# Attention probabilities scaled on GpSimd and turned by DMA, with the values stationary, in a fused hybrid mixer layer

### What is the reference?

```python
z = x @ W_in + b_in                     # q | k | v | gate_attn | x_lru | gate_lru
# group A: windows of 192 keys for each chunk of 64 queries, 16 query heads, 4 key heads
s = q @ k.T * HEAD_DIM ** -0.5 - slope * dist
m = maximum(max(s), sink)
e = exp(s - m)
p = e / (sum(e) + exp(sink - m))
o = p @ v
# group B: causal depthwise conv of width 4, then a gated linear recurrence h
u = concat(o * silu(g_attn), h * silu(g_lru))
y = layer_norm(ALPHA * x + u @ W_out)
```

### What does the change do?

- T becomes N: VectorE inverts the sum that ScalarE's exponentials accumulate (the sink is one more column of them), GpSimd scales the four parts of the probabilities into a zero-padded tile, and one DMA from SyncE's queue turns the tile of 128 x 1024 bf16. Two scaled tiles and four turned tiles are kept.
- V takes the values as the stationary side and the turned probabilities as the moving side; its result already stands with channels on partitions, so O has no transposes.
- Scores take two query heads in one 128-wide stationary tile: four matmuls a unit where there were eight. The queries are scaled by 1/8 when they leave PSUM.
- Weight blocks and the second half of the output weights are loaded in pieces of at most 512 elements. GpSimd goes through the order table too, with weight loads placed after the groups that free their buffer.
- The ring of PSUM banks for the projection has four banks instead of three, and the blocks and steps have an order of their own.

```diff
-BLOCKS = ("x0 K0 g0 q0 q1 x1 q2 g1 q3 V x2 K1 q4 g2 x3 q5 q6 g3 x4 q7 a4 g4 x5 a5 a6 g5 x6 a7 a0 g6 x7 a1 g7 a2 a3"
+BLOCKS = ("x0 K0 g0 q0 q1 q2 x1 g1 V q3 x2 K1 q4 g2 x3 q5 g3 q7 x4 q6 g4 a4 x5 a6 a5 g5 x6 a7 a0 g6 x7 a3 a1 g7 a2"
           .split())
...
+RING = (0, 1, 2, 5)
+WPACK = 2048
...
+    nc = bass.Bass("TRN2", target_bir_lowering=False, dynamic_dma_scratch_size=8192)
...
-    P = sb("P", [128, 2, 4, 194], BF16)
+    Pe = sb("Pe", [128, 2, 4, 194], BF16)
+    P = sb("P", [128, 2, 4, 256], BF16)
     PTs_at = place["at"]
-    PTs = sb("PTs", [128, 2, 1024], BF16)
+    PTs = sb("PTs", [128, 4, 8, 128], BF16)
...
             for a in range(2):
-                for gp in range(2):
-                    for h in range(2):
-                        rows = slice(64 * h, 64 * h + 64)
-                        if i < 16:
-                            kt = KT[rows, j, c0 + ko_:c0 + ko_ + nk]
-                        else:
-                            kt = KTs[rows, j, i - 16, :]
-                        ins = e.matmul(PS[64 * gp:64 * gp + c1 - c0, 3 + h, a * 192:a * 192 + nk],
-                                       lhsT=QT[rows, 4 * j + 2 * a + gp, c0:c1], rhs=kt, start=True, stop=True)
+                for h in range(2):
+                    rows = slice(64 * h, 64 * h + 64)
+                    if i < 16:
+                        ins = e.matmul(PS[:, 3 + h, a * 192:a * 192 + nk],
+                                       lhsT=QT[rows, 2 * j + a, i, :, :].rearrange("p g q -> p (g q)"),
+                                       rhs=KT[rows, j, c0 + ko_:c0 + ko_ + nk], start=True, stop=True)
+                    else:
+                        for gp in range(2):
+                            ins = e.matmul(PS[64 * gp:64 * gp + NS, 3 + h, a * 192:a * 192 + nk],
+                                           lhsT=QT[rows, 2 * j + a, 16, gp, NS * (i - 16):NS * (i - 15)], rhs=KTs[rows, j, i - 16, :],
+                                           start=True, stop=True)
             st_mm.on(ins)
...
-        def turn(p, n):
-            j, i = UNITS[p][n]
-            u = PL.unit[(p, n)]
-            ko_, nk = keys_of(p, i)
-            if n == 0:
-                e.wait_ge(c_idb.sem, 16)
-            e.wait_ge(ex_a.sem, u + 1)
-            bank_wait(5)
-            pt = PS[:, 5, :].bitcast(BF16)
-
-            if i >= 16:
-                parts = [(0, 0, 128, 0), (128, 0, NS, 512)]
-            elif i % 2 == 0:
-                parts = [(0, 0, 128, 0), (128, 0, 64, 512)]
-                parts = parts[1:] if ko_ else parts
-            else:
-                parts = [(64, 0, 128, 0), (0, 64, 128, 512)]
-                parts = parts[:1] if ko_ else parts
-            for k0, r0, r1, col in parts:
-                for w in range(4):
-                    ins = e.transpose(pt[r0:r1, col + w * 128:col + (w + 1) * 128], P[:, u % 2, w, k0:k0 + r1 - r0],
-                                      identb[:])
-            tp_mm.on(ins)
-            free[5] = (pc_d, u + 1)
+            free[3] = free[4] = (sb_d, u + 1)
 
         def values(p, n):
             j, i = UNITS[p][n]
             u = PL.unit[(p, n)]
-            ko_, nk = keys_of(p, i)
+            b = 6 + u % 2
             if n == 0:
                 e.wait_ge(v_d.sem, PL.vn[(p, NTILE[p] - 1)])
                 if p == 1:
                     e.wait_ge(cv_in.sem, 32)
-            e.wait_ge(pc_d.sem, u + 1)
-            bank_wait(7)
-
+            e.wait_ge(tr_in[u % 4].sem, 16 * (u // 4 + 1))
+            bank_wait(b)
             if i >= 16:
-                parts = [(Vc[:, i - 16, :, :], 0, 128, 0), (Vn[:, i - 16, :, :], 0, NS, 512)]
-            elif i % 2 == 0:
-                parts = [(V[:, i // 2, :, :], 0, 128, 0), (V[:, i // 2 + 1, :, :], 0, 64, 512)]
-                parts = parts[1:] if ko_ else parts
+                parts = [(0, Vc[:, i - 16, :, :], 128), (1, Vn[:, i - 16, :, :], NS)]
             else:
-                parts = [(V[:, (i + 1) // 2, :, :], 0, 128, 0), (V[:, (i - 1) // 2, :, :], 64, 128, 512)]
-                parts = parts[:1] if ko_ else parts
-            for pi, (vt, r0, r1, col) in enumerate(parts):
-                for w in range(4):
-                    ins = e.matmul(PS[:, 7, w * 65:(w + 1) * 65],
-                                   lhsT=PTs[r0:r1, u % 2, col + w * 128:col + (w + 1) * 128],
-                                   rhs=vt[r0:r1, 2 * j + w // 2, :], start=(pi == 0 and w == 0),
-                                   stop=(pi == len(parts) - 1 and w == 3))
+                parts = [(0, V[:, (i + 1) // 2 - i % 2, :, :], 128), (1, V[:, i // 2 + 1, :, :], 128)]
+                parts = parts[1:] if p == 0 and i < 2 else parts
+            for q, (half, vt, nk) in enumerate(parts):
+                for h in range(2):
+                    ins = e.matmul(PS[64 * h:64 * h + 64, b, 0:256].rearrange("p (a q) -> p a q", a=2),
+                                   lhsT=vt[0:nk, 2 * j + h, :], rhs=PTs[0:nk, u % 4, 4 * h + half:4 * h + half + 3:2, :],
+                                   start=(q == 0), stop=(q == len(parts) - 1))
             pv_mm.on(ins)
-            free[7] = (nm_d, 3 * (u + 1))
-
-        def o_turn(p, n):
-            u = PL.unit[(p, n)]
-            e.wait_ge(nm_d.sem, 3 * (u + 1))
-            bank_wait(6)
-            pt = PS[:, 6, :].bitcast(BF16)
-            for a in range(2):
-                ins = e.transpose(pt[:, a * 128:(a + 1) * 128], osb[:, u % 2, a * 128:(a + 1) * 128], identb[:])
-            ot_mm.on(ins)
-            free[6] = oev_sig(p, n)
+            free[b] = oev_sig(p, n)
 
...
-                ev_a.on(e.activation(out=QT[:, num(blk), lo:hi], in_=src, func=AF.Identity, bias=bia))
+                ev_a.on(e.activation(out=QT[:, num(blk) // 2, lo // 64:hi // 64, num(blk) % 2, :],
+                                     in_=src.rearrange("p (c q) -> p c q", q=64), func=AF.Identity, bias=btq[:, i:i + 1],
+                                     scale=0.125))
...
+            e.wait_ge(tt_d.sem, u + 1)
+            if u >= 2:
+                e.wait_ge(nm_p.sem, u - 1)
             for w in range(4):
-                if w == 0:
-                    e.wait_ge(tt_d.sem, 3 * u + 3)
-                    if u >= 2:
-                        e.wait_ge(tp_mm.sem, u - 1)
-                        e.wait_ge(nm_d.sem, 3 * (u - 1))
-                ins = e.activation(out=P[:, u % 2, w, ko_:ko_ + nk + 1], in_=ssc[:, u % 2, w, ko_:ko_ + nk + 1],
-                                   func=AF.Exp, scale=0.125, bias=negm[:, u % 2, w:w + 1])
+                ins = e.activation(out=Pe[:, u % 2, w, 0:nk + 1], in_=ssc[:, u % 2, w, ko_:ko_ + nk + 1], func=AF.Exp,
+                                   bias=negm[:, u % 2, w:w + 1], accum_out=den[:, u % 2, w:w + 1])
             ex_a.on(ins)
 
         def o_move(p, n):
             j, i = UNITS[p][n]
             c0, c1 = cols_of(i)
-            e.wait_ge(ot_mm.sem, PL.unit[(p, n)] + 1)
+            u = PL.unit[(p, n)]
+            e.wait_ge(pv_mm.sem, u + 1)
             o_a.on(e.copy(out=uT[:, 4 * j:4 * j + 4, c0:c1],
-                          in_=PS[:, 6, :].bitcast(BF16)[:, 0:256].rearrange("p (g q) -> p g q", g=4)[:, :, 0:c1 - c0]))
+                          in_=PS[:, 6 + u % 2, 0:256].rearrange("p (g q) -> p g q", g=4)[:, :, 0:c1 - c0]))
 
...
-        def normed(p, n):
-            j, i = UNITS[p][n]
+            e.wait_ge(sb_d.sem, k)
+            k = mx_d.on(e.tensor_reduce(out=nmx[:, u % 2, :], in_=here, axis=AX.X, op=ALU.max, negate=True))
+            e.wait_ge(mx_d.sem, k)
+            tt_d.on(e.tensor_tensor(out=negm[:, u % 2, :], in0=nmx[:, u % 2, :], in1=nsk[:, 4 * j:4 * j + 4], op=ALU.min))
+
+        def inverted(p, n):
             u = PL.unit[(p, n)]
-            ko_, nk = keys_of(p, i)
-            ov = PS[:, 7, 0:260].rearrange("p (w d) -> p w d", w=4)
-            e.wait_ge(pv_mm.sem, u + 1)
-            k = nm_d.on(e.tensor_tensor(out=den[:, u % 2, :], in0=ov[:, :, 64], in1=P[:, u % 2, :, ko_ + nk], op=ALU.add))
-            e.wait_ge(nm_d.sem, k)
-            k = nm_d.on(e.reciprocal(out=rinv[:, u % 2, :], in_=den[:, u % 2, :]))
-            e.wait_ge(nm_d.sem, k)
+            e.wait_ge(ex_a.sem, u + 1)
             if u >= 2:
-                e.wait_ge(ot_mm.sem, u - 1)
-            nm_d.on(e.tensor_tensor(out=osb[:, u % 2, :].rearrange("p (a h d) -> p h a d", a=2, h=2),
-                                    in0=ov[:, :, 0:64].rearrange("p (h a) d -> p h a d", h=2),
-                                    in1=rinv[:, u % 2, :].rearrange("p (h a) -> p h a", h=2).unsqueeze(3)
-                                    .to_broadcast([128, 2, 2, 64]), op=ALU.mult))
-
-        def p_move(p, n):
-            u = PL.unit[(p, n)]
-            e.wait_ge(tp_mm.sem, u + 1)
-            if u >= 2:
-                e.wait_ge(pv_mm.sem, u - 1)
-            if p == 1 and n < 2:
-                e.wait_ge(v_out.sem, 16 * 3)
```

(132 more changed lines are left out.)

38 lines of the change are left out of this document (10 added, 28 removed).

### What did one profiled run look like?

The page is one execution under the profiler, slowest core; times in us unless marked ns, Lnnn a source line. Parts: engine busy times, 40 slices in busy tenths (PEclk is TensorE's granted clock), DMA queues, the critical chain, the costliest instruction groups (busy, mean ns, idle before and its releaser), DMA issues.

```text
span 951.0 us, 17346 instructions; the slowest of 8 cores (941.4 to 951.0 us)
## 1 busy us (share of the span) xinstructions
PE 890.6 (94%) x5928; PEld 480.9 (51%) x5928; DVE 614.3 (65%) x1154; ACT 463.5 (49%) x818; POOL 71.0 (7%) x137
## 2 busy tenths in 40 slices
PE   4789999999999897999999999999999997999993
PEld 1234655554544443444556766666666654444441
DVE  1026678878888832656705488888889897155656
ACT  0056566866767811222245559485767865021221
POOL 9000001000000040000020000000000000000000
PEclk9999999999999998999999999999999999999997
DMA  9998065633333269998585222333233222964323
GB/s 122 160 188 144 4 110 90 111 64 57 59 67 63 39 125 218 246 227 230 169 162 94 46 34 51 68 46 63 43 57 65 45 45 45 196 258 175 150 86 111
DMA packets 27070, 103.07 MB, mean 108 GB/s; under 512 B 4188, under 2 KB 7388, under 8 KB 20648
## 3 DMA queue, kind: packets, MB, share of 16 engines
q0 software_dynamic: 19920, 60.33, 39.3%
q1 hardware_dynamic: 7064, 41.62, 12.6%
HBM read 144.53 MB, written 18.14 MB: 171 GB/s over the span
## 4 chain that ended last, share of the span: by engine, by line
PE 71%; DVE 10%; DMA 8%; issue 6%; POOL 2%; ACT 2%; DVEq 1%; ACTq 0%; POOLq 0%; SPq 0%
PE p_PS L523 37%; PE p_PS L689 22%; DMA s_wb<-win 5%; PE p_PS L642 3%; PE p_PS L536 3%; DMA s_woA<-wouta 3%; PE p_PS L668 2%; PE p_PS L617 2%; DVE s_nmx L1028 1%; DVE s_ssc L1023 1%; DVE s_yy L1156 1%; DVE s_gA L910 1%; DVE s_PTs L1057 1%; POOL s_w L1203 1%; POOL s_xT L1200 1%
## 5 line engine op out<-in xcount | busy, mean ns | idle before, releaser
L523 PE MATMUL p_PS<-s_xT,s_wb 128*128 128x512 bf16 (+2 forms) x2528 | 465.7, 341 | 4.2 <-DMA s_wb<-win 2.8
L523 PEld LDWEIGHTS p_PS<-s_xT,s_wb 128*128 128x128 bf16 x2528 | 240.3, 98 | 195.3 <-issue 11.5
L888 ACT ACTIVATE p_PS<-s_yy,s_lnst 128x2048 f32<-128x2048 f32 (+1 forms) x17 | 33.5, 1972 | 217.3 <-DVE s_lnst L1181 217.3
L689 PE MATMUL p_PS<-s_woA,s_uT 128*128 128x512 bf16 (+1 forms) x544 | 129.5, 385 | 4.1 <-DMA s_woA<-wouta 4.1
L689 PE MATMUL p_PS<-s_woB,s_uT 128*128 128x512 bf16 (+1 forms) x544 | 127.7, 382 | 3.7 <-ACT p_PS L888 2.7
L1173 DVE SCALAR_TENSOR_TENSOR s_yy<-s_yy,p_PS 128x512 f32<-128x512 f32 (+1 forms) x68 | 44.9, 683 | 115.4 <-PE p_PS L689 84.0
L857 ACT ACTIVATE s_P<-s_ssc,s_negm 128x193 bf16<-128x193 f32 (+3 forms) x272 | 99.9, 443 | 26.1 <-DVE s_osb L1045 25.7
L689 PEld LDWEIGHTS p_PS<-s_woA,s_uT 128*128 128x128 bf16 (+1 forms) x544 | 54.2, 100 | 70.6 <-issue 8.9
L689 PEld LDWEIGHTS p_PS<-s_woB,s_uT 128*128 128x128 bf16 (+1 forms) x544 | 53.7, 99 | 69.1 <-issue 7.1
L1196 POOL DMA_DIRECT2D s_wb<-win x62 | 33.0, 541 | 654.7 <-PE p_PS L523 644.0
L798 ACT ACTIVATE s_tA<-p_PS,s_bth 128x512 f32<-128x512 f32 (+2 forms) x80 | 48.7, 609 | 47.4 <-PE p_PS L523 33.8
(11 more groups left out here) (133 smaller groups left out, 859.6 us busy)
## 6 DMA issues: line engine op xcount, KB each, us to landing
s_wb<-win POOLq DMA_DIRECT2D x62, 512.0 KB, 5.7
s_yy<-xp SPq DMA_DIRECT2D x16, 1024.0 KB, 10.6
yp<-s_yy SPq DMA_DIRECT2D x15, 1024.0 KB, 4.5
s_woA<-wouta POOLq DMA_DIRECT2D x8, 1024.0 KB, 16.2
s_xT<-xt POOLq DMA_DIRECT2D x16, 272.0 KB, 69.7
s_xT<-xt POOLq DMA_DIRECT2D x16, 256.0 KB, 18.6
s_woB<-woutb POOLq DMA_DIRECT2D x4, 1024.0 KB, 12.9
s_w<-w POOLq DMA_DIRECT2D x16, 128.0 KB, 17.0
```

The lines of the kernel that those rows point to most:

```text
L523: ins = e.matmul(PS[:, b, 0:hi - lo], lhsT=wpart(p, i, k), rhs=xT[:, k, lo:hi], start=(k == 0), stop=(k == 15))
L689: ins = e.matmul(PS[0:nr, b, :], lhsT=uT[:, k, t * 128:t * 128 + nr], rhs=rhs, start=(k == 8), stop=(k == 7))
```

### How fast was the old version?

| what | before |
|---|---|
| median of 3 runs | 952.69 us |
| profiled execution, its own time | 952.03 us |
| span of its slowest core | 951.0 us |
| TensorE busy | 890.6 us (94%) |
| VectorE busy | 614.3 us (65%) |
| ScalarE busy | 463.5 us (49%) |
| GpSimd busy | 71.0 us (7%) |
| wait of TensorE for the first columns of x | 19.5 us |
| one weight block, issue to landing | 5.7 us (median of 62) |

### What was predicted before the run?

TensorE was taken to bound the kernel where the change acts. From 952.7 us, 83 us of transposes, scores and values come off, giving 870 us; 12 us for new waits make 882 us, range 862 to 922 us (8 in 10).

### Faster or slower?

Slower: a run takes 1.4% more time than it did.

The changed kernel takes 966.79 us (median of 10 runs, 957.63 to 976.32) against 952.52 us for the kernel before (10 runs): 1.0136 times the time, 95% interval [1.0111, 1.0161]. It is slower by about 1.4%, where 7% less was forecast. In some executions of both kernels and of the experiments, a few cores show a lower granted clock than the rest over a long stretch; where the text names undisturbed cores, it leaves out those with such a stretch.

The account below looks back on a forecast made before the run.

Parts of the forecast that it names:

- That is 83 us, all on TensorE.: Attention on TensorE: transposes, scores and values together were to save 83 us, from 952.7 to 870 us.
- 67.7 us for the transposes: TensorE in attention: eight transposes of a unit (48.6 us in all) and two of its result (19.1 us) go away.
- the forecast's rate: Transposes of the probabilities on TensorE: removing all eight of a unit was counted at 48.6 us in all.
- 11 us for the scores: Scores on TensorE: 512 matmuls cost 22.7 us; half as many of the same 192 columns save about 11 us.
- if pairs still overlap: Condition on the scores' gain: about 11 us if pairs of matmuls still overlap, nothing if they don't.
- 4 us for the values: Values on TensorE: from about 0.52 to 0.45 us a unit with four streams of 256 columns, about 4 us gained.
- I add 12 us.: Allowance against the gain: 12 us for late weights, late tiles and the end of each pass, giving 882 us.
- A plain store of 256 KB lands in 3.0 us: DMA of the probabilities: a plain store's 3.0 us was set beside one unit in 9 us, 68 in 620 us.
- is mostly hidden: DMA turns between scaling and values: at some 5 us each they are mostly hidden, with several halves of a group between.
- The strongest way to the other side: DMA queue: turns holding it 10 us each take 680 us for 68; about 1013 us. Slower by over 2%: 0.12.
- The mechanism that the forecast began with: Attention stretches: TensorE busy 280.7 of 290 and 318.4 of 330 us; only work taken from it shortens the path.

### Why was the prediction wrong?

The forecast was 882 us, in a range of 862 to 922 us, with faster at 0.80; it came to 966.79 us, 1.4% slower. Two steps of the sum failed: the gain on TensorE, put at 83 us and measured as 43 us, and the allowance for new waits, put at 12 us and measured as 60 us.

**The main cause of the slower time is one wait at the end of the first pass.** The probabilities are turned by a DMA, and TensorE's sums over the values wait for it. The last turn of that pass is issued 0.2 us behind the first of four 1 MB loads of the output weights. On the slowest core it lands after 37.7 us, on the fastest after 9.0 us; TensorE has nothing else to do and stands for 35.9 us. With these loads held until the tile had landed, that turn took 3.9 to 4.8 us on every core, TensorE waited 2.1 to 3.0 us for it, and the kernel took 940 to 943 us, 0.9913 times the kernel before and 22 to 25 us less than as changed. With the loads in packets of 1024 instead of 8192 bytes every core waited 8.3 to 8.9 us, and the kernel took 940 us in the fastest of its four runs. With a plain copy of 128 packets in the place of each turn the wait was 6.9 to 9.9 us, beside the same large loads. So the long wait needs both sides, the many small packets of the turn and the large ones of the loads; the change gave the weight blocks small packets, but not these loads. Measured a second time, as it was, the changed kernel was 1.5% slower than the kernel before, with waits of 12 to 34 us at this place on five of eight cores.

How they share the DMA engines is shown only in part. A turn consists of 1024 packets of 256 bytes, and a packet of these loads takes 0.63 us. If 16 engines share the turn alike and each small packet stands behind a large one, it takes 64 x 0.63 = 40 us, an estimate. On the slowest core 641 of the 1024 had gone within 11 us of the issue; the rest took 25 us more, 6 us of it with almost nothing moving and then about one small packet for each large one. In the Trainium skill, "DMA: Bandwidth & Descriptors", section "Queues, rings and completion order", it is stated that each DMA engine goes round robin between its queues, a packet at a time, where a packet is a bundle of descriptors, typically 9 to 17. The trace agrees that both queues move together, with 28 small packets for 22 large ones in 2 us; it doesn't tell the engines apart, so it doesn't show how long one turn of the round is. Why some cores get through in 9 us with the same order of issue stays open.

**"That is 83 us, all on TensorE."** It was 43 us. The sum of TensorE's matmul intervals, each from one start to the next and counted up to 0.45 us, fell from 892.7 to 849.5 us (medians of eight cores).
- *67.7 us for the transposes.* This was the groups' busy time, which counts pipelined ends that overlap with the next group. Their own intervals add up to 55.8 us (core 7); for the transposes of the probabilities that is 83 ns each, and not the 92 ns of busy time divided by count. And even that isn't saved whole: with 460 of 528 transposes left out of the kernel before and all else kept, the cores with a granted clock of 0.98 or more gained 10 us (945.9 to 935.6 us, medians), where the forecast's rate gave 42 us. A step on TensorE has a price as a step, 197 ns for a lone transpose against 56 ns for one among eight, and waits fill up what is left.
- *11 us for the scores, "if pairs still overlap".* Pairs do overlap, and the gain is nothing: the scores' intervals are 19.6 us before and 20.3 us after. Before, the eight matmuls of a unit on 64 x 64 tiles started four at a time, at 0, 3, 7, 10 and then 107, 110, 114, 117 ns. The four on 64 x 128 tiles start two at a time, at 0, 3 and then 93, 96 ns. Both take two rounds, so the 44 ns a matmul of before already held an overlap of four, and now one costs 85 ns (21.7 us for 256).
- *4 us for the values.* About 6 us (30.8 to 25.0), as forecast or a little better.
- *Not in the sum, the changes of tile shape:* the projection's intervals grew by 16 us on core 7 (462.2 to 477.9 us). A scores or values step now starts 310 ns after the last projection matmul in place of 216 ns (medians), some 95 times, 9 us in all. The timeline of core 5 shows both kinds of step between groups of eight matmuls:

```profile
323.45 0.34 PE L617 MATMUL p_PS<-s_KT,s_QT 64*128 64x192 bf16 x4
323.72 1.90 PE L528 MATMUL p_PS<-s_xT,s_wb 128*128 128x512 bf16 x8
325.55 0.41 PE L645 MATMUL p_PS<-s_PTs,s_V 128*64 128x256 bf16 x4
325.89 1.90 PE L528 MATMUL p_PS<-s_xT,s_wb 128*128 128x512 bf16 x8
```

Eight matmuls at 216 ns are 1.73 us, and 1.83 us pass from 323.72 to 325.55. Before, most such steps began with full 128 x 128 matmuls, which entered at 216 ns, and the change of shape came later, between the small groups, where it was counted with the transposes. The Trainium skill, "TensorEngine Tiling (Array Packing)", section "Key Properties", states that a change of tiling mode drains TensorE; the 94 ns here agree.

- *Not in the sum, the clock:* on core 7 TensorE's granted clock stood at its lower level (1.2 GHz) for 34 us between 20 and 900 us of the span, where it was 17 us before, and each such stretch began during a wait of TensorE or up to 2 us behind one. A matmul of 512 columns then starts 427 ns after the last instead of 216. That makes up most of the other 7 us of the projection's growth, and over all groups such slow intervals cost about 14 us now and 4.5 us before (medians of eight cores, an estimate from the intervals at either level). Here is such a stretch, which began in a wait of 4.09 us for the cast, until 559.49 us on core 7; its clock of 0.50 is the third column from the end. The second row is of the timeline within it:

```profile
557.70:564.50 6.80, 5.01 (x20) 2.10 (x21) 3.02 (x7) 6.34 (x22) 2.17 (x5) 0.50 1.08 164
```

```profile
562.34 2.96 PE L528 MATMUL p_PS<-s_xT,s_wb 128*128 128x512 bf16 x8
```

The same eight matmuls that took 1.83 us above take 2.80 us here, up to the next start at 565.14.

**"I add 12 us."** On the slowest core waits rose by 60 us (intervals above 0.45 us: 31.5 us on the slowest core before, 91.4 us on the slowest now). Waits for turned tiles account for about 42 us more than the waits they replace, 36 of them at one place. The recurrence's gates wait 19 us more and the scores 6 us more, and some other waits are shorter. Of the gates' waits on the slowest core, 6.3 us are for their own late weights and 14.3 us for a cast on ScalarE. Behind the cast stand two causes (core 7): in three of ten waits, 9.6 of 17.1 us, it stands in ScalarE's order behind exponentials which wait for GpSimd's scaling, and in the others it waits itself for VectorE's convolution. Taking out 52 us of sums on ScalarE shortened these waits by only about 5 us. The forecast had the right places, late weights, late tiles and the end of each pass, and sized them at a fifth.

**"A plain store of 256 KB lands in 3.0 us", and a turn of some 5 us "is mostly hidden".** This held for most turns, and failed at the last of the first pass. On core 5 a turn lands in 5.4 us in the median, and 60 of 68 cost TensorE no wait. What the comparison with a store left out is the number of packets, which counts where large loads stand beside it. The Trainium skill, "Advanced Engine Details and Errata", section "X-Bar Transpose (TRN2)", states that transposing DMAs are as fast as regular ones. The runs bear that out only roughly: plain copies of the same 256 KB in the same places landed in 2.2 us at best and in 3.2 to 4.1 us in the median of a core, turns in 3.0 us at best and in 5.1 to 6.0 us in the median.

**"The strongest way to the other side": each turn holds its queue for 10 us.** Not so: on core 5 the other 67 turns landed 3.0 to 12.2 us after their issue. The danger was at one issue, where large loads stood in the queues, and not in the mean.

The mechanism that the forecast began with, TensorE bounds and VectorE's relief is worth nothing by itself, held: VectorE lost 72 us of work and no run shows a gain from it.

### What carries over to other kernels?

Price a step that leaves a busy engine by the starts of the instructions around it, not by its group's busy time; a short step costs its entry and exit whatever it holds, and waits take up part of what is freed. Look in the starts also for what already overlaps: halving the number of instructions saves nothing where twice as many ran side by side. Before moving work to a DMA that an engine will wait for, list what else is issued within a few microseconds of it, above all at the end of a pass, and count packets on both sides: many small ones beside a few large ones took 37.7 us on one core and 9.0 us on another here, and 4 to 5 us with the large ones held. Look at every core, since the metric is the slowest and such a collision strikes some cores only.

### What did the runs show of the hardware that was not expected?

During the long wait on core 5 the DMA engines were busy but moved little: in the 2 us from 346 us on, twelve packets of 8192 bytes took 10.6 us each in the mean, where 0.62 us is usual. Such packets go with the late turns. In the two profiled executions of the changed kernel, the turn at the end of the first pass landed after 14 us or more on ten cores, and on nine of these 10 to 20 packets of the loads took over 2 us before it landed; on the six cores where it landed within 10 us, none or one did. Nothing in these runs says what held them.

In the experiments some cores were granted a clock between the usual two levels (1.2 and 2.4 GHz). A stretch of core 2 in the kernel with plain copies in the place of the turns, where the last three columns are clock, DMA share and GB/s:

```profile
80.00:230.00 150.00, 148.79 (x707) 64.50 (x705) 88.83 (x135) 91.94 (x224) 39.45 (x82) 0.81 0.55 88
```

Matmuls of 512 columns started 262 ns apart there, and 216 ns apart on core 0 in the same stretch.

GpSimd took 590 ns to scale one part of a unit of 128 x 192 bf16 and 154.6 us for all 272 parts, and ScalarE 192 ns for each read of its sum.
